# A two-layer decoder step: expert tokens in three parts of 88, counts and first gate products moved, decode attention in column groups

**Profiler page.** The page is one execution under the profiler, slowest core; times in us unless marked ns, Lnnn a source line. Parts: engine busy times, 40 slices in busy tenths (PEclk is TensorE's granted clock), DMA queues, the critical chain, the costliest instruction groups (busy, mean ns, idle before and its releaser), DMA issues. The chain is left out here.

```text
span 1678.5 us, 23236 instructions
## 1 busy us (share of the span) xinstructions
PE 1449.6 (86%) x8322; PEld 978.3 (58%) x8322; DVE 724.5 (43%) x1483; ACT 317.9 (19%) x610; POOL 178.5 (11%) x182
## 2 busy tenths in 40 slices
PE   6988978969888799998879889789698887999997
PEld 3967567956577534443359675679465774343442
DVE  3674546473453312222356645374734442122223
ACT  1123403110120211111111243121013020111111
POOL 0040000000000222220101300000000004122210
PEclk9998989979998689999999989999699985999999
DMA  4451022126135289999635500212252361999995
GB/s 177 151 201 50 1 46 72 50 89 226 38 138 217 88 343 388 406 385 377 245 128 170 184 32 0 67 51 90 79 196 91 111 256 41 389 377 397 395 379 214
DMA packets 89962, 307.79 MB, mean 183 GB/s; under 512 B 16368, under 2 KB 19200, under 8 KB 88192
## 3 DMA queue, kind: packets, MB, share of 16 engines
q1 hardware_dynamic: 86784, 295.94, 47.1%
q0 software_dynamic: 3072, 10.49, 1.8%
HBM read 403.07 MB, written 3.98 MB: 243 GB/s over the span
## 5 line engine op out<-in xcount | busy, mean ns | idle before, releaser
L497 PE MATMUL bank<-hT,wf 128*128 128x264 f32 x1024 | 250.4, 403 | 33.5 <-PEq L200 19.6
L497 PEld LDWEIGHTS bank<-hT,wf 128*128 128x128 f32 x1024 | 201.0, 200 | 75.5 <-issue 23.5
L2075 PE MATMUL bank<-moe_wover,moe_scr 128*32 128x512 f32 x512 | 189.7, 611 | 10.5 <-DMA moe_wover<-in_w_gu 10.5
L2075 PE MATMUL bank<-moe_wbase,moe_scr 128*32 128x512 f32 x1024 | 190.8, 618 | 0.0
L2033 PEld LDWEIGHTS bank<-moe_G,moe_hTM 128*128 128x128 f32 (+1 forms) x576 | 102.9, 207 | 116.3 <-issue 85.4
L2033 PE MATMUL bank<-moe_G,moe_hTM 128*128 128x256 f32 (+1 forms) x576 | 165.7, 381 | 0.0
L2308 DVE TENSOR_TENSOR xT<-xT,bank 128x264 f32<-128x264 f32 x192 | 73.3, 425 | 192.6 <-PE bank L2104 192.6
L2091 PE MATMUL bank<-moe_wover,moe_acT 128*32 128x512 f32 x256 | 88.7, 596 | 15.2 <-DMA moe_wover<-in_w_d 11.5
L2091 PE MATMUL bank<-moe_wbase,moe_acT 128*32 128x512 f32 x512 | 88.8, 596 | 7.5 <-ACT moe_acT L2170 6.5
L1947 POOL MEMSET moe_wover<- 128x3072 f32 x2 | 5.3, 2659 | 826.9 <-DMA wf<-in_w_gate 826.9
L2151 ACT COPY moe_scr<-bank 128x256 f32<-128x256 f32 x96 | 35.8, 373 | 288.6 <-PE bank L2033 288.6
(11 more groups left out here) (510 smaller groups left out, 2235.5 us busy)
## 6 DMA issues: line engine op xcount, KB each, us to landing
moe_wbase<-in_w_gu SPq DMA_DIRECT2D x256, 512.0 KB, 8.7
moe_wbase<-in_w_d SPq DMA_DIRECT2D x128, 512.0 KB, 8.1
moe_wover<-in_w_gu SPq DMA_DIRECT2D x128, 512.0 KB
wf<-in_w_gate SPq DMA_DIRECT2D x64, 512.0 KB, 3.5
moe_wover<-in_w_d SPq DMA_DIRECT2D x64, 512.0 KB
proj_wfm<-in_w_fm SPq DMA_DIRECT2D x28, 512.0 KB, 3.3
wbr<-in_w_br SPq DMA_DIRECT2D x16, 512.0 KB, 3.7
mix_wo<-in_w_out SPq DMA_DIRECT2D x16, 512.0 KB, 4.3
```

The costliest lines, as they stand in the source:

```text
L497: mm = pe.matmul(E["bank"][to][:, 0:T], F["wf"][slot][:, k, :], E["hT"][:, k, :], start=k == 0, stop=k == KT - 1)
L2075: mm = pe.matmul(bank[0][W * p:W * p + W, :], HS[q // GROUP % 2][:, k, at + W * p:at + W * p + W], w[p][:, 512 * (k % 2):512 * (k % 2) + 5 ...
```

**Timings so far.**

- median of three runs: 1677.84 us (1673.1 to 1678.71)
- profiled execution: its time / its span: 1680.34 us / 1678.5 us
- PE busy: 1449.6 us (86%)
- PEld busy (weight loads, beside PE): 978.3 us (58%)
- DVE busy: 724.5 us (43%)
- ACT busy: 317.9 us (19%)
- POOL busy: 178.5 us (11%)
- mean granted TensorE clock: 0.93 of full
- HBM read: 403.07 MB, 243 GB/s over the span

**Computes.**

```python
def block(x, pos, lp, mla_past, gdn_s0, conv0, mem_k, mem_v):
    ...
    ckv_all = jnp.concatenate([mla_past[0].astype(ckv.dtype), ckv], axis=1)
    kn = rmsnorm(jnp.einsum('nsr,rhe->nshe', ckv_all, lp['mla_w_uk']), lp['mla_kn_g'])
    b_out = mla_attention(qn, qr, kn, kr_all, ckv_all, lp['mla_w_uv'], pos, k_pos).reshape(n, t, W_B)
    ...
    m_out = mem_attention(mq, mem_k.astype(mq.dtype), mem_v.astype(mq.dtype)).reshape(n, t, W_M)
    ...
    x = x + hier_moe(rmsnorm(x, lp['norm2_g']), lp)

def hier_moe(x, lp):
    ...
    pg = jax.nn.softmax((xf @ lp['moe_wg']).astype(jnp.float32) + lp['moe_bg'].astype(jnp.float32), axis=-1)
    g_w, g_idx = lax.top_k(pg, 1)
    ...
    e_w, e_idx = lax.top_k(jax.nn.softmax(le_sel, axis=-1), TOP_K)
    e_w = e_w / jnp.sum(e_w, axis=-1, keepdims=True) * g_w
    ...
    act = jax.nn.silu(jnp.einsum('md,edf->mef', xf, lp['moe_w_gate'])) * jnp.einsum('md,edf->mef', xf, lp['moe_w_up'])
    y = jnp.einsum('mef,efd->md', act * comb[:, :, None], lp['moe_w_down'])
```

**Change tried.** In decode attention, token n now writes column group n % 4, so that the products of four tokens go to different 32 rows of the bank; the rows hold two tokens each in every group of 32 (8 rows used), tiles behind them have 128 partitions instead of 32, and constants are laid out for it. A copy of the transposed probabilities is gone; VectorE reads them from PSUM. In the expert stage the parts are 88, 88, 88; the turning of the third part comes after the counts; the item table and the slots are turned after four of the eight first gathers; the first quad's gate products stand between the rest of that work.

```diff
+    THIRD = T // 3
+    THIRDS = tuple((THIRD * c, THIRD) for c in range(3))
...
# memory attention, phase mem
-            for i in range(16):
-                mm = pe.matmul(bank[5][0:32, 0:MEM], qblk[:, i, :], ckT[:, i // 2, i % 2, :], start=i == 0,
-                               stop=i == 15)
+            for a, t in ((0, 0), (0, 1), (1, 0), (1, 1)):
+                for g in range(4):
+                    n = 4 * a + g
+                    mm = pe.matmul(bank[5][32 * g:32 * g + 32, 0:MEM], qblk[:, 2 * n + t, :], ckT[:, n, t, :],
+                                   start=a + t == 0, stop=a + t == 2)
...
-            for i in range(16):
-                mm = pe.matmul(bank[5][0:32, 0:256], pblk[:, i % 2, i // 2, :], cv[:, i // 2, i % 2, :],
-                               start=i == 0, stop=i == 15)
+            for a, half in ((0, 0), (0, 1), (1, 0), (1, 1)):
+                for g in range(4):
+                    n = 4 * a + g
+                    mm = pe.matmul(bank[5][32 * g:32 * g + 32, 0:256], pblk[:, half, n, :], cv[:, n, half, :],
+                                   start=a + half == 0, stop=a + half == 2)
...
# latent attention of the decode tokens, phase mlad
-                    at = PAGES * n + 4 * half
-                    mm = pe.matmul(bank[half][0:32, :], qblk[:, n, :],
-                                   ckT[:, at:at + 4, :].rearrange("p a b -> p (a b)"), start=n == 0, stop=n == N - 1)
+                    at, o = PAGES * n + 4 * half, 32 * (n % 4)
+                    mm = pe.matmul(bank[half][o:o + 32, :], qblk[:, n, :],
+                                   ckT[:, at:at + 4, :].rearrange("p a b -> p (a b)"), start=n < 4, stop=n >= 4)
...
             for p in range(PAGES):
-                mm = pe.transpose(bank[7][:, 32 * p:32 * p + 32], sc[:, P * p:P * p + P], ident[0:32, 0:32])
-            mm.then_inc(S("pT_done"), 1)
+                mm = pe.transpose(bank[0 if p < 4 else 7][:, P * (p % 4):P * (p % 4) + P], sc[:, P * p:P * p + P], ident)
+                if p % 4 == 3:
+                    mm.then_inc(S("pT_done"), 1)
             for p in range(PAGES):
                 pe.wait_ge(S("pblk_ready"), p + 1)
                 for n in range(N):
-                    i = N * p + n
-                    mm = pe.matmul(bank[5][0:32, 0:RANK], pblk[:, p, n, :], ck[:, n, RANK * p:RANK * p + RANK], start=i == 0,
-                                   stop=i == NPG - 1)
+                    o = 32 * (n % 4)
+                    mm = pe.matmul(bank[5][o:o + 32, 0:RANK], pblk[:, p, n, :], ck[:, n, RANK * p:RANK * p + RANK],
+                                   start=p == 0 and n < 4, stop=p == PAGES - 1 and n >= 4)
...
-            nc.scalar.activation(ssq[:], ssq[:], ACT.Sqrt, bias=E["epsc"][:], scale=1.0 / HD)\
+            nc.scalar.activation(used, used, ACT.Sqrt, bias=E["epsc"][:], scale=1.0 / HD)\
...
-            step(nc.vector.tensor_copy(pT[:].rearrange("p a b -> p (a b)"), bank[7][:, 0:PAGES * 32]))
...
# expert stage, TensorE
-            pe.wait_ge(S("h_split"), 4)
-            for c, (t0, n) in enumerate(CHUNKS):
+            def split_turn(c):
+                t0, n = THIRDS[c]
...
+            pe.wait_ge(S("h_split"), 4)
+            split_turn(0)
+            split_turn(1)
             pe.wait_ge(S("both_ready"), 1)
...
-            pe.wait_ge(S("table_ready"), 1)
-            pe.matmul(bank[1][:, 0:2 * OVER], ones[0:NE, :], table[:].rearrange("p a b -> p (a b)"), start=True,
-                      stop=True).then_inc(S("items_done"), 1)
...
+            split_turn(2)
...
+            pe.wait_ge(S("G_ready"), 3)
+            pe.wait_ge(S("hTM_ready"), 12)
+            for k in range(4):
+                gather(0, k, 4 + k)
+            pe.wait_ge(S("table_ready"), 1)
+            pe.matmul(bank[1][:, 0:2 * OVER], ones[0:NE, :], table[:].rearrange("p a b -> p (a b)"), start=True,
+                      stop=True).then_inc(S("items_done"), 1)
+            for c, (t0, n) in enumerate(THIRDS):
+                mm = pe.transpose(bank[2][0:2, t0:t0 + n], tq[0:n, Q_SLOT, :, c], ident[0:n, 0:n])
+            mm.then_inc(S("tokT_done"), 1)
+            for c in range(4):
+                pe.wait_ge(S("hs_ready"), 2 * c + 2)
+                gate_up(0, c)
+                if c < 2:
+                    for k in (4 + 2 * c, 5 + 2 * c):
+                        pe.wait_ge(S("hs_ready"), k - 3)
+                        gather(0, k, 4 + k % 4)
+                if c == 2:
+                    pe.wait_ge(S("tokT_ready"), 1)
+                    for r in range(2):
+                        mm = pe.matmul(bank[2 + r][:, 0:T], selr[:, r, :], tokT[:], start=True, stop=True)
+                    mm.then_inc(S("rows_done"), 1)
+            pe.wait_ge(S("wB_ready"), 1)
+            pe.wait_ge(S("items_ready"), 1)
...
+            mm.then_inc(S("wS_done"), 1)
+            for c in range(4):
+                next_gather(0, c)
...
# expert stage, VectorE
-            for g in range(QUADS // GROUP):
-                step(ts(shifted[:, g], tq[:, Q_SLOT], float(-GCOLS * g), None, ALU.add), "shifted",
-                     wait=g == 0)
...
+            for g in range(1, QUADS // GROUP):
+                step(ts(shifted[:, g], tq[:, Q_SLOT], float(-GCOLS * g), None, ALU.add), "shifted", wait=False)
```

More of the change, by code:

```diff
@@ L114, in constants @@
     n = np.arange(NS_TOK)
[L115 to L120, removed]
+    col = np.arange(32)
+    own = (col[None, :] // H == n[:, None] // 4)
+    row_n, row_h = 4 * (p % 32 // H) + p // 32, p % H
+    row_n[p % 32 >= 2 * H] = -1
+    put("m832", np.broadcast_to(own, (P, NS_TOK, 32)))
+    put("sel832", n[:, None] == row_n[None, :])
+    put("selrow", row_n[:, None] == n[None, :])
+    put("qr", own[None] & (n[None, :, None] % 4 == (p // ROPE)[:, None, None]))
+    put("hsel", row_h[:, None] == np.arange(H)[None, :])
     gn, gh, gv = p // 16, p // 4 % 4, p % 4
@@ L525, in memory @@
         sc = ph.sb("sc", [P, 2, H, MEM])
[L526 removed]
+        scs = ph.sb("scs", [P, MEM])
         mx = ph.sb("mx", [P, 2, H])
[L528 removed]
+        mxs = ph.sb("mxs", [P, 1])
         sm = ph.sb("sm", [P, 2, H])
[L530 removed]
+        sms = ph.sb("sms", [P, 1])
         pT = sq[:].rearrange("p k m -> p (k m)").rearrange("p (s h t) -> p s h t", s=2, h=H)
[L533 removed]
         pblk = ph.sb("pblk", [P, 2, NS_TOK, 32])
[L535 removed]
+        outs = ph.sb("outs", [P, H, HD])
         ckT = ph.sb("ckT", [P, NS_TOK, 2, MEM])
@@ L605, in _ @@
             for half in range(2):
-                mm = pe.transpose(bank[7][:, 32 * half:32 * half + 32], scs[:, P * half:P * half + P],
-                                  C("ident")[0:32, 0:32])
+                mm = pe.transpose(bank[7][:, P * half:P * half + P], scs[:, P * half:P * half + P], C("ident"))
             mm.then_inc(S("psT_done"), 1)
@@ L638, in _ @@
                 mm = pe.matmul(bank[t][:, 0:NS_TOK], outs[:, 2 * t:2 * t + 2, :].rearrange("p a b -> p (a b)"),
-                               C("selrow")[0:32, :], start=True, stop=True)
+                               C("selrow"), start=True, stop=True)
             mm.then_inc(S("outsT_done"), 1)
@@ L734, in _ @@
             dve.wait_ge(S("psT_done"), 1)
-            step(nc.vector.tensor_copy(psT[:].rearrange("p a b -> p (a b)"), bank[7][:, 0:64]))
             for half in range(2):
-                last = nc.vector.tensor_tensor(pblk[:, half], C("m832", NS_TOK, 32),
-                                               psT[:, half].unsqueeze(1).to_broadcast([P, NS_TOK, 32]), ALU.mult)
+                rows = bank[7][:, P * half:P * half + P].rearrange("p (g c) -> p g c", g=4)
+                last = nc.vector.tensor_tensor(pblk[:, half].rearrange("p (a g) c -> p a g c", a=2),
+                                               C("m832", 2, 4, 32), rows.unsqueeze(1).to_broadcast([P, 2, 4, 32]),
+                                               ALU.mult)
                 step(last, *(["pblk_ready"] if half else []))
             dve.wait_ge(S("outs_done"), 1)
-            step(nc.vector.tensor_tensor(outs[:], bank[5][0:32, 0:256].rearrange("p (h e) -> p h e", h=H),
-                                         C("hsel")[0:32, :].unsqueeze(2).to_broadcast([32, H, HD]), ALU.mult),
+            step(nc.vector.tensor_tensor(outs[:], bank[5][:, 0:256].rearrange("p (h e) -> p h e", h=H),
+                                         C("hsel").unsqueeze(2).to_broadcast([P, H, HD]), ALU.mult),
                  "outs_ready", wait=False)
@@ L1080, in mla_decode @@
         qr = ph.sb("qr", [P, N, H])
-        qrblk = ph.sb("qrblk", [P, 2, 32])
+        qrblk = ph.sb("qrblk", [P, 2, P])
         prod = ph.sb("prod", [N, H * QK])
         so = ph.sb("so", [N, H])
-        sox = ph.sb("sox", [N, N, H])
+        sox = ph.sb("sox", [N, 32, H])
         sqr = B["kr"][:].rearrange("p n c -> p (n c)").rearrange("p (r c) -> p r c", r=RAW)
[L1086 to L1090, removed]
+        ssq = ph.sb("ssq", [P, PAGES, P])
+        rT = ph.sb("rT", [P, PAGES * P])
```

(118 more changed lines are left out.)

35 lines of the change are left out of this document (15 added, 20 removed).

**Effect.** Run time went down by 5.9%.

The changed kernel takes 1581.11 us, the median of ten runs (1571.38 to 1593.02), against 1678.98 us for the kernel before, timed beside it. The ratio is 0.9406, with a 95% interval of 0.9368 to 0.9444. The forecast was 1630 us, with a range of 1612 to 1650: faster, as forecast, but the gain of about 98 us is twice the 48 us that were predicted.

A forecast was written before the change was run, and what follows sets the result against it. TensorE was taken to bound the kernel at both changed places. Attention minus 24 us and expert set-up minus 2 make minus 26 a layer, minus 52; with 4 us kept back, about 1630 us, range 1612 to 1650.

The forecast's parts named there:

- parts of 88 tokens: Expert stage: equal thirds keep six products a gather, so they save nothing there.
- the new order of the set-up: Expert stage: first gathers about 4 us earlier, first gate product waits about 4 us; perhaps minus 2 us a layer.
- cache scores: Decode attention: four column groups save 10.4 us a layer, about 1.4 us of square root and reciprocal then shows: minus 9.
- latent sums: Decode attention: 128 records take 17 us a layer; at 65 ns each minus 8, less 0.5 for wider transposes.
- Memory attention: Per layer: scores minus 2.5 us of a possible 5; values from 7.2 us to about 2, minus 5.
- The other side: Late item numbers stall first gates 15 us a layer, weight loads at 110 ns hold products; about 1685 us; slower 0.03.

**Why the prediction was too careful: right in attention, wrong in the expert stage.**

**Main cause of the miss: changes of row size.** The prediction said that parts of 88 tokens keep six products a gather, so that they save nothing; with the new order of the set-up it had 2 us a layer for the whole expert stage, which gave 25. That step failed: the count was right and the conclusion wrong, since the products were counted and the forms not priced. Before, a gather ran products on 128, 128, 8, 128, 128 and 8 rows, and each change between 128 and 8 rows held TensorE up by 0.19 us at a granted clock of 1.00: three such changes within the gather and one before the product behind it. Without any, a gather took 0.90 us instead of 1.48 and the next product 0.49 instead of 0.68. With the two 8-row products put side by side, one change within, the gather took 1.09 us. With the sizes kept but the small part padded with zeros to 128 rows the gathers were as quick as with equal parts (96.1 us busy in all, against 165.7 before), and that kernel took 0.970 of the time before. Changing only the sizes to 88 gave 0.9736, some 45 of the 98 us. That the cost comes at the change is shown; what the engine does in it is not.

The Trainium skill has a rule for this on its page "TensorEngine Tiling (Array Packing)", section Key Properties: "Changing tiling mode (not just tile) drains the TensorE". Its section Available Configurations lists modes of 128, 64 and 32 rows. The traces agree, if a product on 8 rows runs in a mode of few rows and one on 88 rows in that of 128: 8-row products beside 128-row ones cost 0.19 us a change, and with 88 rows throughout a gather is no slower than with 128 rows throughout (0.90 against 0.89 us). Other sizes were not tried, so where the border lies stays open. Gate products in four column groups stand next to gathers on all columns in every kernel here, so what a change of columns costs was not tried either. The 0.19 us is from this case.

**The sign was in the trace before.** The group of 8-row gathers had 80.0 us for 192 records and the 128-row one 106.9 us for 384: the small product took 0.42 us and the sixteen times taller one 0.28 us. The prediction did not ask why a form with fewer rows was dearer.

**Where part of this gain went.** Gathers fell from 165.7 to 98.6 us busy and the spreading products from 72.0 to 64.8, 74 us in two layers, but the expert stage gained only 50. After the change the wait for overflow weights (those loaded by an item number that the routing finds) rose from 11.2 to 26.2 us in layer 2. This loss is bytes: with the base loads (those whose expert is known beforehand) cut to a quarter of their bytes, three parts of 88 saved 81 us, with full loads 45, while the same cut on the kernel before changed nothing (ratio 1.0004). In layer 1 alone, whose routing the cut leaves as it is, the savings are 40.0 and 20.7 us. So the kernel before was bound by TensorE there, and the quicker one partly by the weight loads. Of those 36 us, 25 are the added waits (47.6 us with full loads, 22.3 with short ones); the rest was not followed, but from the second quad of layer 2 on the mean granted clock was 0.95 with full loads and 0.98 with short ones, and the gate products on base weights were busy for 196.2 us against 187.7.

**Decode attention: right mechanism, one term too small.** The prediction had four column groups cut the cache scores by 10.4 us a layer; busy time fell from 28.2 to 7.7 us in two layers, 10.3 a layer. For the latent sums it took 8 us a layer off, at a pace of 65 ns a record; they fell from 34.1 to 8.5 us, 12.8 a layer, at 33 ns a record. This is the term that was sized too small. The single-column products it took its pace from, 58 ns each, were no floor; they all wrote one column group, which may be why. The stretch from scores to value products fell by 21.5 us, where 16.5 was forecast: 23.1 us of products less 1.6 that showed elsewhere, where the forecast had 1.9 for that.

**Memory attention: about right.** Forecast were 7.5 us a layer; the stretch to the first router product fell by 5.3 us in layer 1. Its products gave more: scores fell from 7.1 to 1.9 us and values from 7.2 to 2.9, 9.5 us in layer 1. Two things took some of it back: a new wait of 2.8 us for VectorE (`mem_kv`), and the products of branch output and mixing behind it, 61.7 us instead of 58.2 in that stretch, with a mean granted clock of 0.92 instead of 0.97. Attention as a whole was forecast at 24 us a layer; layer 1 gave 26.2 us by the cuts (21.5, less 0.6, and 5.3) and layer 2 23.7.

**The set-up's new order: about nothing, as forecast.** The first gathers do start before the item table, 15.5 us after the last router product instead of 19.4, and the first gate product does wait for the item numbers: 2.6 us after the slot turns, where about 4 was forecast. From the last router product to the second quad's first gate the full change took 52.1 us and the kernel with only the sizes changed 52.8, the kernel before 66.1. One loss offsets part of it: the first quad's down products took 5.03 us instead of 3.64.

**The other side did not come.** The rival was a stall of 15 us a layer, and weight loads that hold the products at their old pace. The stall was 2.6 us. The weight loads' mean of 110 ns is no pace: records of the latent sums followed one another at 33 ns.

**What stays open.** How much of the 98 us is attention: the kernel with the attention part alone took 0.9633 of the time before, which is 56 to 67 us. Against three traces of kernels on the same chip whose attention was unchanged it saved 51 to 63 us, and by the traces of before and after, 26.2 and 23.7 us, 50. The granted clock differs between these traces (0.89 to 0.94 in these stretches), so the value can't be had more closely.

**What to carry to other kernels.**

Look at the groups by form, not at sums: when a form with fewer rows costs more a record than a full one, the order of shapes costs time, not the arithmetic. Cut a remainder into equal parts, pad it with zeros, or at least run all small products next to each other; a product padded to 128 rows cost less here than two changes of row size (a padded gather took 0.89 us, one with three changes 1.48). And before counting on a faster TensorE, ask how close the loads beside it are to their own limit: here 36 of 81 us were lost to them.

**What the runs showed of the hardware that was not expected.**

- A change between 128-row and 8-row products costs 0.19 us on TensorE at a granted clock of 1.00, in either direction, and the product behind the change pays it even if its own operands are unchanged (0.68 against 0.49 us). At a granted clock of 0.50 eight gathers in a row, with four changes each, took 2.47 us each, and without a change 1.29: 0.30 us a change, by (2.47 - 1.29) / 4.
- Products with 32 stationary columns and 128 moving ones, on four column groups in turn, ran at 33 ns a record against 133 ns on one group, four times the pace.
- Of 22.0 us of waits for conditional overflow loads, 20.2 stay when the other loads bring a quarter of their bytes. Which part of such a load they come from was not tried.
